# A two-layer fp32 decoder trunk: where the last block's down weights land in each FFN, and the order of two pieces of work in the mixers

**Profile.** One profiled execution on the slowest core, in us unless ns is written; L12 is line 12 of the kernel. 1 busy time (PEld: TensorE's weight loads), 2 busy tenths in 40 slices (PEclk: granted clock), 3 DMA queues, 4 the chain that ended last, 5 costly groups with the idle time before them and its releaser, 6 DMA issues.

```text
span 994.0 us, 13635 instructions
## 1 busy us (share of the span) xinstructions
PE 977.4 (98%) x4723; PEld 821.9 (83%) x4723; DVE 787.3 (79%) x1530; ACT 490.3 (49%) x776; POOL 107.5 (11%) x126
## 2 busy tenths in 40 slices
PE   8999999999999999999999999999999999999997
PEld 6888888898888888887888888888889888888886
DVE  4988988756759888887898888868758678988884
ACT  6353453667654534344635343565536464453533
POOL 6000000054511000000200000030001520000000
PEclk9999999999999999999999999999999999999999
DMA  9565756442644566567275665647740333756532
GB/s 314 184 234 191 229 165 224 169 138 85 221 159 159 168 226 209 170 217 241 71 251 173 210 202 178 224 125 238 256 135 1 120 135 127 242 177 215 177 120 85
DMA packets 126639, 178.13 MB, mean 179 GB/s; under 512 B 3162, under 2 KB 103604, under 8 KB 126592
## 3 DMA queue, kind: packets, MB, share of 16 engines
q1 hardware_dynamic: 122544, 170.37, 51.8%
q10 hardware_dynamic: 3232, 5.77, 1.7%
q0 software_dynamic: 816, 1.37, 0.4%
HBM read 176.41 MB, written 1.09 MB: 179 GB/s over the span
## 4 chain that ended last, share of the span: by engine, by line
PE 88%; DVE 6%; ACT 3%; DMA 1%; issue 1%; POOL 0%; ACTq 0%; DVEq 0%; POOLq 0%
PE ps L1002 84%; DVE w_lo L1422 2%; DVE ps L1522 2%; PE ps L1196 1%; ACT w_hi L712 1%; PE ps L1040 1%; DMA raw_down<-in_l_ffn_wd 1%; PE ps L1016 1%; DMA x<-in_x 1%; ACT xt_hi L728 0%; DVE down_lo L1542 0%; PE ps L1244 0%; ACT down_hi L818 0%; DVE moba_q L1454 0%; POOL rstd L679 0%
## 5 line engine op out<-in xcount | busy, mean ns | idle before, releaser
L1002 PE MATMUL ps<-w_hi,xt_hi 128*128 128x512 f32 (+3 forms) x912 | 355.4, 390 | 1.5 <-DVE w_lo L1422 1.5
L1002 PE MATMUL ps<-w_lo,xt_hi 128*128 128x512 f32 (+3 forms) x912 | 352.4, 386 | 0.0
L1002 PE MATMUL ps<-w_hi,xt_lo 128*128 128x512 f32 (+3 forms) x912 | 352.3, 386 | 0.0
L1422 DVE TENSOR_TENSOR w_lo<-raw,w_hi 128x2048 fp32r<-128x2048 f32 (+3 forms) x112 | 245.5, 2230 | 50.9 <-ACT w_hi L712 50.9
L712 ACT ACTIVATE w_hi<-raw 128x2048 fp32r<-128x2048 f32 (+3 forms) x116 | 211.4, 1870 | 12.0 <-PE ps L1002 5.2
L1522 DVE STREAM_TRANSPOSE ps<-h 32x128 f32<-32x128 f32 x640 | 206.6, 323 | 9.4
L1002 PEld LDWEIGHTS ps<-w_hi,xt_hi 128*128 128x128 f32 x912 | 172.1, 189 | 34.9 <-DVE w_lo L1422 2.0
L1002 PEld LDWEIGHTS ps<-w_hi,xt_lo 128*128 128x128 f32 x912 | 172.0, 189 | 33.7
L1002 PEld LDWEIGHTS ps<-w_lo,xt_hi 128*128 128x128 f32 x912 | 172.2, 189 | 32.6
L802 ACT ACTIVATE ht_hi<-ps 128x512 fp32r<-128x512 f32 x40 | 24.0, 599 | 294.1 <-DVE ps L1522 294.1
L1002 PE MATMUL ps<-down_hi,ht_hi 128*128 128x512 f32 x320 | 125.0, 391 | 0.4 <-DVE down_lo L1542 0.3
(11 more groups left out here) (194 smaller groups left out, 842.4 us busy)
## 6 DMA issues: line engine op xcount, KB each, us to landing
raw_down<-in_l_ffn_wd SPq DMA_DIRECT2D x44, 1024.0 KB, 5.0
raw<-in_l_ffn_wg SPq DMA_DIRECT2D x42, 1024.0 KB, 7.3
raw<-in_l_ffn_wu SPq DMA_DIRECT2D x42, 1024.0 KB, 9.8
raw<-in_l_w_in SPq DMA_DIRECT2D x5, 2048.0 KB, 9.4
raw<-in_l_w_out SPq DMA_DIRECT2D x4, 2048.0 KB, 7.9
raw<-in_l_w_in SPq DMA_DIRECT2D x2, 1536.0 KB, 8.4
gpost<-in_l_ffn_post ACTq DMA_DIRECT2D x4, 512.0 KB, 5.2
bias<-bias_rows ACTq DMA_DIRECT2D x1, 2048.0 KB, 13.8
```

The lines of the kernel that those rows point to most:

```text
L1002: return pe.matmul(dst, lhs, rhs, start=start, stop=stop, skip_group_check=True)
L1422: dve.tensor_tensor(part(w_lo), part(raw), part(w_hi).bitcast(F32), ALU.subtract).then_inc(main_lo, 1)
```

**Timings so far.**

- Time, median of 3: 991.38 us
- Profiled execution, its own time: 995.74 us
- its span: 994.0 us
- TensorE (PE) busy: 977.4 us, 98%
- VectorE (DVE) busy: 787.3 us, 79%
- ScalarE (ACT) busy: 490.3 us, 49%
- mean granted TensorE clock: 0.996 of full speed
- mean DMA rate: 179 GB/s
- chain that ended last: PE 88%, DVE 6%, ACT 3%, DMA 1%, issue 1%
- raw<-in_l_ffn_wu, 1024 KB, issue to landing: 9.8 us
- raw_down<-in_l_ffn_wd, 1024 KB, issue to landing: 5.0 us

**Task.**

```python
D_MODEL, SEQ, D_FF = 1024, 256, 2816

def sandwich(x, pre, post, fn, weight):
    return x + weight * rms_norm(fn(rms_norm(x, pre)), post)

def swiglu(h, wg, wu, wd):
    return (jax.nn.silu(h @ wg) * (h @ wu)) @ wd

def mixer_swa_mla(h, w_in, sinks, q_norm, w_uq, kv_norm, w_ukv, w_out, rel_table):   # layer 0
    qa, ka, va, cq, ckv, kr = split_cols(h @ w_in, AB_COLS)
    o_a = band_attention(qa, ka, va, A_WINDOW, ..., sinks)
    q = rms_norm(cq, q_norm) @ w_uq            # the MLA queries
    kv = rms_norm(ckv, kv_norm) @ w_ukv
    ...
    return concatenate([o_a, o_b]) @ w_out

def mixer_nsa_moba(h, w_in, pe_k, pe_v, wk1, wk2, wv1, wv2, w_out, rel_table):       # layer 1
    qc, kc, vc, ks, vs, kw, vw, gl, qd, kd, vd = split_cols(h @ w_in, CD_COLS)
    o_cmp, p_cmp = nsa_compressed(qc, kc, vc, pe_k, pe_v, wk1, wk2, wv1, wv2)  # silu((t + pe) @ w1) @ w2
    ...
```

**Change tried.** Three edits. The down weights of each FFN's last block land in `xn` (as `raw_end`) with a semaphore of their own, by a load that is issued in each FFN behind the down load of block 1, and `late_down` is gone. In the second mixer ScalarE and VectorE split main block `n0 + 3` ahead of the second compressed input (`zv`). In the first mixer TensorE computes the MLA queries of tile 0 ahead of the turns of `qa`.

```diff
+        raw_end = xn[:, :, :].rearrange("p t c -> p (t c)")
...
@@ sync queue, FFN
-                        if j == 0 and late_down:
-                            late_down()
...
                         if j >= 1:
                             down_wait(d0 + j - 1)
                             ffn_down(s, j - 1)
+
+                    sp.wait_ge(d_lo, 2 * (d0 + 1))
+                    last = a[f"{s}_wd"].rearrange("(j c p) n -> j p c n", p=P, c=FC)[FBLOCKS - 1]
+                    sp.dma_start(raw_end.rearrange("p (c n) -> p c n", c=FC), last).then_inc(end_landed, 16)
                     with sp.Fori(0, (FBLOCKS - PEEL) // 2) as i:
...
-                    def late_down(s=s, d=d0 + FBLOCKS - 1):
-                        down_wait(d)
-                        ffn_down(s, FBLOCKS - 1)
-                    if s == STAGES[-1]:
-                        late_down()
...
@@ sync queue, both mixers
-                        if b == 0:
-                            late_down()
-                            late_down = None
...
@@ ScalarE, down_rows
+                    if isinstance(jc, int) and jc == FBLOCKS - 1:
+                        act.wait_ge(end_landed, 16 * (u + 1))
+                        act.activation(down_part(end_hi, part), down_part(raw_end, part), ACT.Copy).then_inc(d_hi, 1)
+                        return
                     if part == 0:
-                        act.wait_ge(down_landed, g(16 * (d0 + jc + 1), 16))
-                    dst = end_hi if isinstance(jc, int) and jc == FBLOCKS - 1 else down_hi
-                    act.activation(down_part(dst, part), down_part(raw_down, part), ACT.Copy).then_inc(d_hi, 1)
+                        act.wait_ge(down_landed, g(16 * (u * (FBLOCKS - 1) + jc + 1), 16))
+                    act.activation(down_part(down_hi, part), down_part(raw_down, part), ACT.Copy).then_inc(d_hi, 1)
...
@@ ScalarE, second mixer
-            for i, z in enumerate((zk, zv)):
+
+            def z_high(i, z):
                 act.wait_ge(t_done, job_base[("kvk", "kvv")[i]] + 1)
                 act.activation(z_part(i, 0), z, ACT.Copy).then_inc(z_hi, 1)
+            z_high(0, zk)
+            split_main(n0 + 3)
             project_out(j0 + 2, 4, lambda t: [(stage[:, t, 0:512], ps[:, 2 + t, :])], tiles=(1,))
-            split_main(n0 + 3)
+            z_high(1, zv)
             split_main(n0 + 4)
...
@@ TensorE, first mixer
-            pe.wait_ge(proj_out, OUT["w_in0"][2])
-            turn_four("qa", 256)
-
+
+            def turn_queries():
+                pe.wait_ge(proj_out, OUT["w_in0"][2])
+                turn_four("qa", 256)
...
             for t in range(TILES):
+                if t == 1:
+                    turn_queries()
                 for b in range(2):
...
@@ VectorE, down_rows
-                    hi, lo = (end_hi, end_lo) if at_end else (down_hi, down_lo)
-                    dve.tensor_tensor(down_part(lo, part), down_part(raw_down, part), down_part(hi, part).bitcast(F32),
+                    rows, hi, lo = (raw_end, end_hi, end_lo) if at_end else (raw_down, down_hi, down_lo)
+                    dve.tensor_tensor(down_part(lo, part), down_part(rows, part), down_part(hi, part).bitcast(F32),
...
```

More of the change, by code:

```diff
@@ L284, in trunk @@
         main_landed = [sem("main_landed0"), sem("main_landed1")]
-        down_landed = sem("down_landed")
+        down_landed, end_landed = sem("down_landed"), sem("end_landed")
         gpost_landed = sem("gpost_landed")
```

**Forecast.** TensorE was taken to bound the kernel, leaving only its waits to win: 0.6 + 1.2 + 0.5 = 2.3 us, from 991.4 to 989.1, and 989.0 with some gain from earlier loads. Range: 986.6 to 991.6 us.

**After the run.** The edit hardly moved the run time (-0.3%).

The changed kernel takes 990.84 us (median of 18 runs, 989.85 to 991.8) against 993.91 us for the kernel before, timed beside it (18 runs, 990.91 to 995.78). The ratio is 0.997 with a 95% interval of 0.9963 to 0.9977: 3.1 us less. The 991.38 us that stand ahead of the prediction were the median of three of those 18 runs of before, and a low one.

What follows compares the result with a forecast made beforehand.

Steps and rivals of the forecast that it cites:

- TensorE bounds the kernel, and only its few waits can be won: Whole kernel: TensorE is busy for 98% of the span, so the change wins at most its few remaining waits there.
- Second mixer, 1.2 us: Fourth block of the second mixer: its split can start 2.2 us earlier, so TensorE's 1.1 us wait goes, winning 1.2 us.
- Second FFN's end, 0.6 us: Last block's down rows, second FFN: weights landing early let TensorE start near 463.7 instead of 464.38, winning 0.6 us.
- First mixer, 0.5 us: First mixer: tile 0's MLA queries start at 223.66 instead of the turns at 224.40, about 0.6 us less 0.1 given back.
- the later turns give back only 0.1: First mixer, at attention's start: query turns placed later may give back 0.1 us of about 0.6 us won.
- Slower by a fuller DMA queue: Fourth main block, each FFN: a megabyte ahead could cost 2.1 us, 8.4 in all, 997.5 us; over 0.5% slower: 0.05.

**Why the prediction was right, and which terms of it were not.**

The main cause of the measured 3.1 us is the second mixer's edit, the earlier split of its fourth block. Alone it took the kernel from 994.04 to 991.62 us (ratio 0.9981, 0.9972 to 0.999). It does so in two ways: TensorE's work comes 1.3 us earlier at the fourth block and 1.5 us some 30 us on, and coming earlier it meets less of a fall of TensorE's clock.

**TensorE bounds the kernel, and only its few waits can be won.** The first half is right: TensorE was busy for 98% of the span, and taking a wait from it shortened the kernel. The second half failed. The waits are not all of what TensorE loses, as at the lower clock it counts as fully busy: both before and after it is 10.00 us busy of 10 from 710 to 720 us, before at a mean clock of 0.83 and after at 1.00. The Trainium skill's page "Perfetto Trace Analysis", in "Identifying the Most-Contended Engine", warns that matmul busy time is not a good measure of how close one is to the roofline, as matmuls are pipelined. The trace agrees with the warning, though what hides in the busy time here is the clock.

**Second mixer, 1.2 us: right, and slightly small.** The prediction let the split of the fourth block follow the addition of places, so that TensorE's 1.1 us wait would go. In the changed kernel the block starts without a wait, 1.3 us earlier than its surroundings; the matmuls behind it are 1.5 us earlier. Putting TensorE back to the old time with dummy transposes while leaving the new order in place took 993.69 us against 993.97 for before (ratio 1.0, 0.9991 to 1.001): the gain lies in the time at which TensorE goes on.

**Second FFN's end, 0.6 us: the step that failed is that a wait seen in one trace was taken for one of every execution.** The profiled pair shows it about as sized (0.7 us). But with the down-weight edit alone the kernel took 994.07 us against 994.04, and five of six kernels traced with the old load have no TensorE wait for `end_lo` at all. In those five ScalarE waits 0.8 to 1.1 us for that load, which VectorE's own work hides; in the trace of before it was 2.3 us.

**First mixer, 0.5 us: the step that failed is that the later turns give back only 0.1.** They gave all of it back. The prediction followed TensorE and ScalarE, and left out that VectorE needs 2.81 us to copy the turned queries before attention can start. Put 1.56 us later, that copy became the new wait, of 0.5 us in the changed kernel. With the turns between the two halves of tile 0's queries the wait went, and the first turn of probabilities came 0.55 us earlier than before.

**Slower by a fuller DMA queue: did not happen.** ScalarE starts the fourth block's split in the second FFN at 327.39 us in the changed kernel, against 327.58, without a wait for its weights. The extra megabyte lands in 7.2 us. Over the whole span ScalarE's waits for the FFNs' up weights (`in_l_ffn_wu`) grew from 1.5 to 2.6 us, none of which reached TensorE.

**What the prediction lacked: the clock.** It put nothing down for it. The mean granted clock was 0.83 in both stretches of 10 us from 710 to 730 us before, and 1.00 after. The page of the profile hides it, since its digits for the clock read 9 in every slice. In the changed kernel's trace, the only one without a fall there, it is 9.4 us from the start of the 32 matmuls of only 16 columns in the second mixer to the first matmul on `w2v`, the second weight of the compressed values; in traces with the short fall it is 11.0 and with the long one 12.5, so the falls cost 1.6 and 3.1 us. Over the runs of before that were timed beside the experiments 33 of 62 had a mean clock of 0.996, as in the traces with the long fall, and 4 had 0.999; of the 18 of the changed kernel it is none and 7. Filling the wait of the kernel before with dummy transposes left the time at 993.77 us and so cleared the idle time of it. Making the old kernel 1.8 us later at this place cost 0.4 us instead of 1.8.

What the clock gave can be estimated as what is left. From the last block's down rows of the second FFN to the 16-column matmuls the second mixer's edit wins 1.5 us. From those rows of the first FFN to those of the second it is 276.88 to 276.94 us with the down-weight edit and 276.91 to 276.97 without it, the trace of before apart (277.59), so neither of the other two edits wins 0.1 us there. Behind the first matmul on `w2v` all ten traces take 268.3 us within 0.1. So of the median's 3.1 us some 1.5 are the clock's, if the part ahead of the first FFN's last down rows, which varies by 2 us from trace to trace, took as long on average. How the time at which the 16-column matmuls come decides on the fall is not settled by these runs. Nor is whether another change ahead of it would bring the fall back; the one execution with the query turns put earlier had the long fall again, and took 993.27 us.

That the predicted change of 2.3 us was near the measured 3.1 is in part luck: two terms that were not there (0.6 and 0.5) stood for one that was not seen. The predicted 989.0 us lies 1.8 us under the measured 990.84, since it also started from a median of 991.4 us that was 2.5 us under that of 18 runs.

**What to carry to other kernels.**

Before counting on a wait of less than a microsecond that a late DMA causes, look for it in a second execution: it may belong to that one alone. When work is moved ahead of a transposition, follow who reads the transposed data, and price that reader too. In a kernel that TensorE bounds, read the granted clock in stretches of 10 us around runs of very narrow matmuls: a fall here cost 1.6 or 3.1 us, more than any wait the change removed, and a shift of TensorE's work by 1.3 to 1.8 us, made 30 us ahead of it, changed how often it came.

**What the runs showed of the hardware.**

The clock fell without a wait of TensorE near. In the trace of before it fell 3.2 us after the start of 32 matmuls of 16 columns, which ran one after another with no wait in the 5.6 us ahead of them. In nine of the ten traces it fell at this place, 2.6 to 4.4 us after their start, and nowhere else but in the last microseconds of the span, when TensorE has no work left. The Trainium skill's page "TensorE: Matmul & The Clock Gate", in "What's actually happening", says that the gate sets the clock by how busy TensorE has been recently, and that there are two states, 1.2 and 2.4 GHz. The traces agree on the two states: the granted clock is 0.50 within a fall, and full-width matmuls start every 0.43 us there and every 0.23 us outside it. So a run of small matmuls can be fully busy in the profile and still be followed by the lower clock. That their small width brings the fall on is only likely, as no run changed them.

Whether and for how long it fell differed between executions of one kernel, and how often it did moved with when the matmuls came. Of 11 runs with them 1.8 us later than before none had a mean clock of 0.996, against 11 of the 21 runs of before beside them. Of 11 with them at the old place, but with the new order of VectorE's and ScalarE's work ahead of them, 6 had it, and of 12 with the new order and no dummy work none.
